# Rotary part of the latent attention scores: 64-row slices instead of two zero-padded 128-row key tables

## The edit

The two zero-padded key tables are gone, with the memsets and copies that built them and the wait for them. The rotary product now takes 64 rows: those of the head in `rs` as weights, and the same partitions of the rotary key in `q_all[:, 0, :]` as the moving operand. The number of matmuls and their columns stay the same.

```diff
@@ attention, GpSimd
                     nc.gpsimd.tensor_copy(qs[:, j, :].unsqueeze(1), q(i, j))
                     nc.gpsimd.tensor_copy(vs[:, j, :, :], v(i, j)).then_inc(sem["staged"], 1)
-            if rope:
-                for j in range(2):
-                    mine, other = slice(64 * j, 64 * j + 64), slice(64 - 64 * j, 128 - 64 * j)
-                    nc.gpsimd.memset(rope[1][j][other], 0.0).then_inc(sem["const"], 1)
-                    pool.wait_ge(sem["const"], 2 * j + 1)
-                    nc.gpsimd.tensor_copy(rope[1][j][mine], rope[2][mine]).then_inc(sem["const"], 1)
-                    pool.wait_ge(sem["const"], 2 * j + 2)
             body(0, 0, True)
@@ attention, TensorE
-            if rope:
-                pe.wait_ge(sem["const"], 4)
-
             def body(i, first):
@@ attention, TensorE, score
                         if rope:
-                            last = nc.tensor.matmul(S[n % 2][:, a:b], rs[:, t * 128:t * 128 + 128], rope[1][j][:, key:key + b - a],
-                                                    start=False, stop=True)
+                            last = nc.tensor.matmul(S[n % 2][:, a:b], rs[64 * j:64 * j + 64, t * 128:t * 128 + 128],
+                                                    rope[1](j, key, key + b - a), start=False, stop=True)
@@ the call
-              rope=(lambda i: q_all[:, one(i + 1), :], (area(19 * T, T), area(MOD_SLOT, T)), q_all[:, 0, :]))
+              rope=(lambda i: q_all[:, one(i + 1), :],
+                    lambda j, a, b: q_all[64 * j:64 * j + 64, 0, a:b]))
```

## What the kernel has to compute

```python
q_rope, k_rope = apply_axial_rope(q_rope, cos, sin), apply_axial_rope(k_rope, cos, sin)   # latent tokens only
k_rope = jnp.broadcast_to(k_rope, (B, T, MLA_HEADS, MLA_ROPE))        # 64 features, one key for all heads
q = jnp.concatenate([q_nope, q_rope], axis=-1)                         # 128 + 64
k = jnp.concatenate([k_nope, k_rope], axis=-1)
s = jnp.einsum('bqhd,bkhd->bhqk', q, k).astype(jnp.float32) * MLA_SCALE
p = jax.nn.softmax(s, axis=-1).astype(v.dtype)
return jnp.einsum('bhqk,bkhd->bqhd', p, v)
```

## Baseline

| | |
|---|---|
| time, median of 3 runs | 5190.05 us (5184.19 to 5212.95) |
| the profiled execution: its time, its span | 5212.95 us, 5211.1 us |
| mean granted TensorE clock of that execution | 0.907 of full speed |
| TensorE matmul busy, share of the span | 4540.8 us, 87% |
| weight loads busy | 2794.5 us, 54% |
| VectorE, ScalarE, GpSimd busy | 38%, 18%, 25% |
| the attention's score products over 128 features (line 470, both attentions) | 163.3 us busy in 480 matmul instructions |

### Its profile

One profiled execution on the slowest core, in us unless ns is written; L12 is line 12 of the kernel. 1 busy time (PEld: TensorE's weight loads), 2 busy tenths in 40 slices (PEclk: granted clock), 3 DMA queues, 4 the chain that ended last, 5 costly groups with the idle time before them and its releaser, 6 DMA issues. The chain is left out here.

```text
span 5211.1 us, 51182 instructions
## 1 busy us (share of the span) xinstructions
PE 4540.8 (87%) x18898; PEld 2794.5 (54%) x18898; DVE 1969.9 (38%) x3891; ACT 954.1 (18%) x2108; POOL 1286.6 (25%) x1493
## 2 busy tenths in 40 slices
PE   7899799999798557888989997986799788798998
PEld 4576455555355436775434444555555455693443
DVE  6543454401455662332048402068700219800001
ACT  3132200001111533432010001024400112010000
POOL 1100499784000488000049100020000000340000
PEclk9999899999898767878999998999999898658999
DMA  4401367552110254321257411100011144663221
GB/s 175 149 1 65 112 194 205 159 157 91 40 50 28 94 163 105 80 75 58 76 157 242 153 70 51 61 18 1 1 48 49 71 157 160 224 189 107 80 73 57
DMA packets 244969, 526.79 MB, mean 101 GB/s; under 512 B 140976, under 2 KB 147632, under 8 KB 215216
## 3 DMA queue, kind: packets, MB, share of 16 engines
q1 hardware_dynamic: 190832, 341.35, 19.9%
q0 software_dynamic: 53664, 182.75, 11.5%
q10 hardware_dynamic: 288, 0.32, 0.0%
HBM read 429.42 MB, written 94.77 MB: 101 GB/s over the span
## 5 line engine op out<-in xcount | busy, mean ns | idle before, releaser
L189 PE MATMUL P<-hu,ring 128*128 128x512 f32 (+1 forms) x4672 | 1665.8, 520 | 118.5 <-PEq L333 40.1
L189 PEld LDWEIGHTS P<-hu,ring 128*128 128x128 f32 x4672 | 892.1, 191 | 892.0 <-issue 849.2
L189 PE MATMUL P<-area,ring 128*128 128x512 f32 (+1 forms) x3104 | 1165.2, 538 | 50.6 <-DMA ring<-in_w_s_glu 24.5
L189 PEld LDWEIGHTS P<-area,ring 128*128 128x128 f32 x3104 | 594.6, 192 | 620.4 <-issue 573.5
L2260 DVE SCALAR_TENSOR_TENSOR hu<-hu,tmp 128x512 f32 (+3 forms) x48 | 44.3, 929 | 798.2 <-ACT tmp L2254 798.2
L1445 POOL TENSOR_TENSOR area<-area 128x512 f32<-128x512 f32 (+2 forms) x128 | 239.3, 1869 | 10.0
L1423 POOL DMA_DIRECT2D area<-s_fa x64 | 40.7, 635 | 798.2 <-POOLq L333 758.4
L1444 POOL TENSOR_TENSOR area<-area 128x512 f32<-128x512 f32 (+2 forms) x128 | 207.3, 1620 | 0.0
L1443 POOL TENSOR_TENSOR area<-area 128x512 f32<-128x512 f32 (+2 forms) x128 | 194.7, 1521 | 28.9 <-DMA area<-in_s_bn 24.4
L1812 DVE SCALAR_TENSOR_TENSOR area<-stat,area 128x1024 f32<-128x1024 f32 x96 | 198.0, 2063 | 9.2 <-DMA stat<-in_w_mod 3.0
L1812 DVE SCALAR_TENSOR_TENSOR area<-area 128x1024 f32<-128x1024 f32 x96 | 187.0, 1948 | 31.6 <-DMA area<-in_w_mod 21.8
(11 more groups left out here) (326 smaller groups left out, 5479.5 us busy)
## 6 DMA issues: line engine op xcount, KB each, us to landing
ring<-in_w_ffn_in SPq DMA_DIRECT2D x44, 1024.0 KB, 5.8
ring<-s_c POOLq DMA_DIRECT2D x32, 1152.0 KB, 6.1
area<-in_w_mod SPq DMA_DIRECT2D x56, 512.0 KB, 4.2
stat<-in_w_mod SPq DMA_DIRECT2D x48, 512.0 KB, 3.5
ring<-in_w_ffn_out SPq DMA_DIRECT2D x16, 1408.0 KB, 6.2
s_c<-area POOLq DMA_DIRECT2D x32, 576.0 KB, 3.4
area<-s_fa POOLq DMA_DIRECT2D x64, 256.0 KB, 7.0
area<-in_s_bn POOLq DMA_DIRECT2D x64, 256.0 KB, 7.6
```

Source lines behind the costliest of these rows:

```text
L189: last = nc.tensor.matmul(c.P[:, 2 * s + j, a:b], c.ring[:, slot, (j * kt + k) * 128:(j * kt + k + 1) * 128], x[:, k, a:b], start=k == 0, ...
```

## On the chip

The kernel now needs 1.2% more time.

The kernel after takes 5259.90 us in the median (5250.32 to 5269.54, 4 runs) against 5197.62 us for the kernel before in the same comparison, a ratio of 1.0124 with a 95% interval of 1.0096 to 1.0152. It is slower by about 62 us, 1.2%. The predicted 5217 us had the direction right and the size too small: 27 us over 5190.05. The measured time lies 1.9 us above the upper end of the range. Of the 43 us between the predicted and the measured time, 7.6 are the kernel before itself, whose median was higher in this comparison than in the time on which the prediction built; the other 35 are cost that the sum did not have.

The account below looks back on a forecast made before the run. The prediction took TensorE to set the attention stage's pace: 160 changes x 0.19 = 30.4 us, less 3.35 for GpSimd's tables, or 27 us more than 5190.05, giving 5217 us, between 5188 and 5258.

Parts of the forecast that it names:

- the sum: Whole kernel: 160 x 0.19 = 30.4 us for changes of height, less 3.35 for the tables, or 27 us more.
- the price of a change: Attention stage: 0.19 us taken for each change between 128-row and 64-row work, from between 0.14 and 0.28.
- TensorE is the limit of this stage: Middle of the attention stage: 44.52 of 45.00 us are matmul time, so TensorE's changes move the kernel's end almost one for one.
- the tables' 3.35 us: Ahead of the first round: two memsets and two copies of GpSimd, 245.17 to 248.52, come off the path once.
- 64 rows make no matmul shorter: Rotary matmuls in the attention: they keep their columns, so half as many rows should not shorten one.
- there are 160 changes: Attention: four changes per latent unit and two per context unit, 32 x 4 + 16 x 2 = 160.
- The strongest way to no loss: Attention: accumulating 512-column passes cover change and load fully, leaving only the GpSimd gain, 5186.7 us; within 0.5% had chance 0.45.
- a late stage of the kernel before: Source of the price: four 128-row instructions take 1.04 us, sixteen 64-row ones 1.90, giving 0.28 us a change at half clock.
- the 0.94 of the middle of the stage: Middle of the attention stage: TensorE's granted clock in the profile before, 0.94.
- clock dips: Attention, where gaps thin TensorE's work: added dips put the range's high end further off than the low one; no separate size.

## Looking back

### Why the prediction was too low: the clock was not in the sum, and the price of a change came out by luck

The main cause of the measured 62 us is that TensorE changes between 128-row and 64-row matmuls 160 times in the attention stage (from the first score matmul to the last value matmul). That costs twice: about 25 us directly, as the array stops at each change, and about 40 us because the granted clock, which falls to half at the pause ahead of each round, now takes 20 to 31 us to return instead of 3 to 7. With the rotary product alone put back to 128 rows (each head's score then gets the rotary part of both heads, which is not the right result) the stage took 190.7 us, against 260.9 with the change and 195.0 before.

- That TensorE is the limit of this stage, so that each change of its work moves the end, was right. The stage grew by 65.9 us and the kernel by about 62; the 3.4 us between are the key tables that GpSimd no longer builds.
- That the tables' 3.35 us come off once was right: the first matmul's wait for GpSimd fell from 7.61 to 4.20 us, and the kernel with the height put back alone took 5190.4 us beside 5198.1 for the kernel before in the same comparison, though with an interval that reaches to no change (0.9966 to 1.0007).
- That 64 rows make no matmul shorter, and that there are 160 changes, was right. The strongest way to no loss, that long matmuls cover a change and the weight load with it, did not hold. The price of about 0.19 us a change came out near. A latent unit (128 queries of a head over all keys) went from 4.14 to 4.88 us at full clock, 0.185 us for each of four changes; a context unit from 2.86 to 3.21, 0.175 for each of two. 32 x 0.74 + 16 x 0.35 = 29.3 us, where the sum had 30.4. Over a whole round (two heads) at full clock a little less is left, as these windows show: first without changes of height, then with them, in a kernel where seven matmuls whose result nobody reads fill each pause.

```profile
344.33:388.72 44.39, 43.87 (x248) 33.21 (x248) 21.44 (x59) 17.10 (x36) 1.29 (x2) 1.00 0.00 0
354.39:405.13 50.74, 50.71 (x250) 30.32 (x250) 21.44 (x59) 17.10 (x36) 1.23 (x2) 1.00 0.00 0
```

- The difference is 6.35 us a round, or 25.4 us in four: the form without changes twice loses 0.35 us in such a round where a transpose waits for ScalarE, which the slower form does not. The mechanism is to be seen in the timeline. In 128-row work the rotary weights load 0.43 us ahead of their matmul, under the product before; at a change the load begins only with the matmul itself. The Trainium skill, "TensorEngine Tiling (Array Packing)", section Tiling Modes, states that a change of the tiling mode drains TensorE, and this trace agrees, with 0.185 us for a change and the load that can no longer hide.
- That the price came out near is luck in its working. It was taken from a late stage of the kernel before, at half clock, where sixteen 64-row instructions with 0.119 us each stood for the pace of work without changes. But those run two at a time, and a 128-row instruction there takes as long as a pair, 0.21 us, as the timeline of the kernel before shows (the number of instructions still to come falls by one, then by two, within 0.21 us):

```profile
4523.22 0.63 PE L1681 MATMUL P<-area 128*128 128x64 f32 x2
4523.43 0.42 PE L1681 MATMUL P<-area 128*128 128x64 f32 x1
...
4525.12 0.64 PE L1689 MATMUL P<-area,ring 64*128 64x64 f32 x4
4525.33 0.42 PE L1689 MATMUL P<-area,ring 64*128 64x64 f32 x2
```

- Read so, the 2.94 us from one 128-row group to the next (four single instructions and eight pairs) hold 12 x 0.213 = 2.56 us of work, and 0.19 us is left for each of two changes at half clock, not 0.28. The full clock would then have stood for 0.10 to 0.19 us, and the 0.19 taken was the upper end of that.
- The step that failed is the clock. The sum took the 0.94 of the middle of the stage as given and left clock dips to the width of the range, unsized. The granted clock of the stage fell from 0.95 to 0.80, with 105.3 us of it at half clock instead of 20.5. With TensorE kept at work on such filler matmuls in the pauses, and all 160 changes in place, the clock stayed full and the stage took 211.5 us: the low clock costs 260.9 - 211.5 = 49.4 us in the kernel after. Before, four rounds at full clock and the three pauses of 8.43 us together would have taken 4 x 44.39 + 8.43 = 186.0 us, so the low clock cost 9.0 of the 195.0. The difference is 40.4 us, and with the 25.4 us of the stops that is the stage's loss, which is split here by subtraction. It is no matter of one profile: over nine executions of the kernel after, the mean granted clock of the whole kernel was 0.901 to 0.906, over 39 of the kernel before in the other comparisons 0.906 to 0.913.
- What could have warned was in the profile before: it has three pauses between rounds, each followed by a dip of the clock. A change that puts stops into just the work that follows such a pause had to be priced with the clock.

What stays open is what exactly keeps the clock down after the pause. With all the 64-row work, but 96 changes instead of 160, it was back quickly (dips of 17.1 us in all, against 105.8). So it was with 160 changes around 64-row matmuls of only 16 columns (13.7 us). Of the kernels here only the one with long 64-row matmuls and 160 changes together had the long dips. A run that varies the number of changes at fixed 64-row work in finer steps was not made.

### What to carry to other kernels

Cutting a zero-padded operand to its real rows saved TensorE nothing here, as the columns stayed the same, and it cost a stop of nearly 0.2 us at full clock wherever 64-row work met 128-row work. Where the short form is wanted for other reasons, put matmuls of one height together: with both rotary products of a unit behind both others, 96 changes instead of 160, the loss fell from 1.2% to 0.2% of the kernel's time. And when a change adds stops to TensorE, look at what the granted clock does after each pause of the stage, and price that apart from the stops.

### What the runs showed of the hardware that was not expected

- A pause of 2.8 us between rounds is followed by half clock in every kernel here that has it, save one round each in three of them; the dips last from 3.4 to 30.7 us, the long ones (20.5 us and more) only in the kernel after. Seven filler matmuls, whose result nobody reads, in each pause kept the clock at 1.00 through all 211.5 us of the stage, changes and all.
- A change of height costs more at half clock, but not double. In the score-only units it is (3.36 - 2.60) / 4 = 0.19 us at full clock, where 2.60 us is the same unit in the kernel with the height put back, and about (6.30 - 2 x 2.60) / 4 = 0.28 us at half clock, if the unit without changes takes twice as long there. Its 512-column products do: in the kernel before two instructions take 1.71 us from start to start at half clock and 0.86 at full.
